# Weight panels split into a high and a low part: cast and subtract in two halves of 1024 columns instead of one whole of 2048

**Profile.** How to read it: one execution, slowest core, us unless ns; L and a number is a source line. 1 busy time by engine, 2 the same in 40 slices (tenths; PEclk the granted TensorE clock), 3 DMA queues, 4 the chain that set the end, 5 groups by cost and what they waited for, 6 DMA issues and landing times.

```text
span 2478.8 us, 33735 instructions
## 1 busy us (share of the span) xinstructions
PE 2404.5 (97%) x12328; PEld 2040.3 (82%) x12328; DVE 1529.2 (62%) x1573; ACT 1145.2 (46%) x1189; POOL 39.5 (2%) x41
## 2 busy tenths in 40 slices
PE   6999999999999999999989999999999999999997
PEld 5878887888888888888778788877888888888885
DVE  5565657476666666644556657474766666665455
ACT  3445435354445445444444554353445455454433
POOL 0000001000000000000010000010000000000000
PEclk9999999999999999999989999999999999999998
DMA  7544465555555555555555445655655555555552
GB/s 238 187 155 152 155 222 187 188 202 187 186 186 188 189 190 193 188 189 200 170 166 187 153 141 163 226 188 187 203 186 186 187 190 191 191 186 189 196 193 102
DMA packets 168451, 456.32 MB, mean 184 GB/s; under 512 B 7544, under 2 KB 11928, under 8 KB 149168
## 3 DMA queue, kind: packets, MB, share of 16 engines
q1 hardware_dynamic: 165536, 440.58, 53.0%
q0 software_dynamic: 2832, 14.67, 1.6%
HBM read 453.12 MB, written 2.10 MB: 184 GB/s over the span
## 4 chain that ended last, share of the span: by engine, by line
PE 91%; issue 3%; DVE 3%; ACT 1%; DMA 1%; POOL 0%; SPq 0%; DVEq 0%; ACTq 0%; POOLq 0%
PE ps L1054 49%; PE ps L1026 26%; PE ps L1032 14%; PE ps L1073 1%; ACT w_hi L419 1%; DMA raw<-in_w_in 1%; PE ps L1202 0%; PE ps L1173 0%; DVE xt L681 0%; DVE xt L705 0%; PE ps L1146 0%; DVE xt L709 0%; DVE scratch L780 0%; DVE xt L706 0%; POOL xt L366 0%
## 5 line engine op out<-in xcount | busy, mean ns | idle before, releaser
L657 DVE TENSOR_TENSOR w_lo<-raw,w_hi 128x2048 fp32r<-128x2048 f32 x416 | 953.5, 2292 | 880.7 <-ACT w_hi L419 878.9
L419 ACT CAST w_hi<-raw 128x2048 fp32r<-128x2048 f32 x416 | 795.2, 1912 | 1241.0 <-PE ps L1054 752.2
L1054 PE MATMUL ps<-w_hi,xT 128*128 128x512 f32 (+1 forms) x3840 | 1172.5, 387 | 0.0
L1054 PEld LDWEIGHTS ps<-w_hi,xT 128*128 128x128 f32 x3840 | 721.4, 189 | 143.8
L1054 PE MATMUL ps<-w_lo,xT 128*128 128x512 f32 (+1 forms) x1920 | 751.3, 391 | 9.7 <-DVE xT L663 8.5
L1026 PE MATMUL ps<-xT,w_hi 128*128 128x512 f32 x2816 | 673.8, 391 | 4.0 <-ACT w_hi L419 4.0
L1026 PEld LDWEIGHTS ps<-xT,w_hi 128*128 128x128 f32 x2816 | 518.5, 189 | 105.2 <-ACT w_hi L419 4.8
L1054 PEld LDWEIGHTS ps<-w_lo,xT 128*128 128x128 f32 x1920 | 363.5, 189 | 88.1 <-issue 11.2
L1032 PEld LDWEIGHTS ps<-xT,w_lo 128*128 128x128 f32 x2816 | 361.0, 191 | 13.7
L1032 PE MATMUL ps<-xT,w_lo 128*128 128x256 f32 x2816 | 365.3, 283 | 0.0
L946 DVE SCALAR_TENSOR_TENSOR work<-scratch,small,work 128x254 f32 (+3 forms) x176 | 76.9, 479 | 6.0 <-DVE work L946 0.2
(11 more groups left out here) (127 smaller groups left out, 778.6 us busy)
## 6 DMA issues: line engine op xcount, KB each, us to landing
raw<-in_w_ffn_up SPq DMA_DIRECT2D x176, 1024.0 KB, 5.1
raw<-in_w_ffn_down SPq DMA_DIRECT2D x88, 1024.0 KB, 4.8
raw<-in_w_in SPq DMA_DIRECT2D x84, 1024.0 KB, 5.0
raw<-in_w_out SPq DMA_DIRECT2D x32, 1024.0 KB, 5.5
raw<-in_w_ple_gate SPq DMA_DIRECT2D x32, 1024.0 KB, 4.9
vec<-in_ln_g POOLq DMA_DIRECT2D x4, 1024.0 KB, 6.8
vec<-in_ln_b POOLq DMA_DIRECT2D x4, 1024.0 KB, 6.0
raw<-in_w_ple_proj SPq DMA_DIRECT2D x4, 1024.0 KB, 4.8
```

The costliest lines, as they stand in the source:

```text
L419: nc.scalar.copy(w_hi[:, at % SPLIT_SLOTS, :], raw[:, at % RAW_SLOTS, :]).then_inc(hi_split, 1)
L657: tt(w_lo[:, at % SPLIT_SLOTS, :], raw[:, at % RAW_SLOTS, :], w_hi[:, at % SPLIT_SLOTS, :].bitcast(F32), ALU.subtract).then_inc(panels_spl ...
L1054: done = mm(bank, x, w, start=first and n == 0, stop=last and n == 2)
```

**Timings so far.**

- time, median of three (lowest, highest): 2476.83 us (2476.77, 2479.84)
- profiled execution, its own time: 2480.49 us
- its span in the trace: 2478.8 us
- TensorE matmul, busy: 2404.5 us, 97%
- VectorE, busy: 1529.2 us, 62%
- ScalarE, busy: 1145.2 us, 46%
- chain that ended last: TensorE 91%, issue 3%, VectorE 3%, ScalarE 1%, DMA 1%
- mean granted clock of TensorE: 0.989

**Reference program.**

```python
for i in range(DEPTH):                       # 2
    proj = x @ w_in[i]                       # 2048 x 5376
    ...                                      # rotary, retention, windowed attention
    mix = concat([ret, att]) @ w_out[i]      # 2048 x 2048
    x = layer_norm(DEEPNORM_ALPHA * x + mix, ln1_g[i], ln1_b[i])
    h = causal_depthwise_conv(x @ w_ffn_up[i], ffn_conv_w[i], ffn_conv_b[i])   # 2048 x 11264
    gate, up = split(h, 2)
    ffn = (silu(gate) * up) @ w_ffn_down[i]  # 5632 x 2048
    ple = (p[i] @ w_ple_proj[i]) * sigmoid(x @ w_ple_gate[i] + b_ple_gate[i])
    x = layer_norm(DEEPNORM_ALPHA * x + ffn + ple, ln2_g[i], ln2_b[i])
```

**Change tried.** Each panel is cast by two instructions of 1024 columns, each of which raises `hi_split`. VectorE waits for each half and subtracts it; only the second subtraction raises `panels_split`. The up-projection's wait on `hi_split` asks for both halves, and every count of `hi_split` is doubled.

```diff
+PANEL_HALVES = (slice(0, PANEL // 2), slice(PANEL // 2, PANEL))
...
                 act.wait_ge(panels_used, layered(l, PANELS, at + 1) + i * step)
-                nc.scalar.copy(w_hi[:, at % SPLIT_SLOTS, :], raw[:, at % RAW_SLOTS, :]).then_inc(hi_split, 1)
+                for cols in PANEL_HALVES:
+                    nc.scalar.copy(w_hi[:, at % SPLIT_SLOTS, cols], raw[:, at % RAW_SLOTS, cols]).then_inc(hi_split, 1)
...
-                dve.wait_ge(hi_split, layered(l, PANELS, at + 1) + i * step)
-                tt(w_lo[:, at % SPLIT_SLOTS, :], raw[:, at % RAW_SLOTS, :],
-                   w_hi[:, at % SPLIT_SLOTS, :].bitcast(F32), ALU.subtract).then_inc(panels_split, 1)
+                for half, cols in enumerate(PANEL_HALVES):
+                    dve.wait_ge(hi_split, layered(l, 2 * PANELS, 2 * at + half + 1) + i * (2 * step))
+                    last = tt(w_lo[:, at % SPLIT_SLOTS, cols], raw[:, at % RAW_SLOTS, cols],
+                              w_hi[:, at % SPLIT_SLOTS, cols].bitcast(F32), ALU.subtract)
+                last.then_inc(panels_split, 1)
...
-                pe.wait_ge(hi_split, layered(l, PANELS, at + 1) + i * UP_BODY)
+                pe.wait_ge(hi_split, layered(l, 2 * PANELS, 2 * at + 2) + i * (2 * UP_BODY))
```

**Estimate beforehand.** TensorE was taken to bound the kernel, with pairs ready 1.26 us early; shorter waits less about 1 us back sum to a gain of 1 to 2 us, so 2475.5 us, between 2471.5 and 2480.

**Effect.** Run time went down by 0.55%.

The changed kernel takes 2464.99 us (median of six runs, 2464.24 to 2466.31), the kernel before 2479.78 us (six runs, 2476.77 to 2480.22): a ratio of 0.9945, 95% interval 0.9932 to 0.9957. That is 14.8 us faster, 0.6%. The prediction was 2475.5 us in a range of 2471.5 to 2480, a gain of 1 to 2 us on the 2476.83 us of the first three runs. The two profiled executions differ by 15.9 us (2478.8 and 2462.9 us of span).

The account below looks back on a forecast made before the run.

Parts of the forecast that it names:

- the durations and the waits for w_lo: Each panel: half cast 1.05 us, half subtraction near 1.225, pair some 0.7 us sooner; most of TensorE's 1.9 us w_lo waits go.
- Nearly all of that only widens the slack: Panel pairs: ending some 0.7 us sooner mostly lengthens the time they are ready before TensorE asks, gaining almost nothing.
- small terms that come to 1 to 2 us: w_lo waits (most of 1.9 us) and perhaps 1 us per layer's beginning gained, about 1 us back at up-projection and first norm.
- The slack of 1.26 us: Panel matmuls on TensorE take 5.46 us, cast plus subtraction 4.20 us, so the pair is ready about 1.26 us early.
- the wait at the start of the up-projection grows by 0.19 us: Start of the up-projection: the two waits for w_hi grow by 0.19 us each, since two half casts take longer.
- the first norm takes back part of the gain: First norm of each layer: subtractions inside it grow by 0.16 us each, part of about 1 us back.
- The rival of the prediction: Crowded attention panels: engines reading raw and w_hi at once slow each other, about 2488 us; slower by over 0.2%: chance 0.08.

**Why the prediction was wrong.**

**The main cause.** Most of the gain comes from VectorE's other work that stands behind the subtraction in its queue: about 10.8 of the 15.9 us between the two profiled executions. The largest part, 8.1 us, lies in the attention steps. There VectorE subtracts the low part, rotates and makes the softmax division in program order, and TensorE waits for the division. The overlapped halves end the subtraction 0.78 us sooner (3.44 us after the start of the cast instead of 4.22), the division ends as much sooner, and the attention steps of each layer take 281.4 us instead of 285.4. With whole panels and the division merely moved ahead of the subtraction and the rotation, the same steps took 281.3 us and the kernel 6.0 us less than before. With halves in these steps alone they took 281.4 us, with halves everywhere else 285.8. With halves but no overlap they took 286.7 us, and the kernel 5.7 us more.

**Right: the durations and the waits for w_lo.** Forecast were 1.05 us for half a cast, about 1.225 us for half a subtraction and a pair that ends some 0.7 us sooner; measured were 1.050, 1.221 and 0.78 us. Two halves back to back cost 1.99 and 2.36 us, a little less than twice one. Of TensorE's 1.9 us of waits for w_lo, most of which were forecast to go, 1.2 went.

**Wrong: "Nearly all of that only widens the slack".** This is the step that failed: the prediction gave the 0.7 us by which a pair ends sooner no worth on the path to the end, but for small terms that come to 1 to 2 us. The slack of 1.26 us was that of w_lo: a panel's 5.46 us of matmuls less the 4.20 us of cast and subtraction. It was taken for the slack of VectorE. But in five or six steps of each layer 2.4 to 4.2 us of other VectorE work, up to the end of the division, follow the subtraction before TensorE gets what it needs, and there the slack was already negative. TensorE's list of waits, from which the waits for w_lo and w_hi were taken, had the line of the division in it: 8 waits and 6.0 us, more than the two others together. The prediction put it at nothing and gave no reason; the division touches no weight.

**Wrong: the wait at the start of the up-projection grows by 0.19 us.** It fell from 2.0 to 1.2 us in both layers. The profile named the cast, and the cast got longer; but TensorE started 2.83 to 2.90 us after VectorE began to add the gate's bias in all eight traces of this case, and in three of them 0.7 to 0.8 us before the named cast was over. Halving the one panel in front of that addition made the stretch 0.72 us shorter in each layer and the kernel 3.1 us faster.

**Half wrong: the first norm takes back part of the gain.** The prediction had each subtraction inside it 0.16 us longer. Two half subtractions did cost more there, 2.36 us for 2.29. But VectorE waited there for the cast of the norm's second panel, 1.06 us before and 0.19 after, and the norm's reciprocal stands behind that panel's subtraction. Cast and subtraction took 4.22 us there before (392.52 to 396.74) and 3.42 us after (386.06 to 389.48). Reciprocal, and the transposes that wait for the norm, before and after (timeline, layer 1):

```profile
396.66 0.16 DVE L702 RECIPROCAL small<-small 128x1 f32<-128x1 f32 x1
...
404.79 1.97 PE L1073 MATMUL ps<-ident,xt 128*128 128x128 f32 x16 [2.25 <-DVE xt L706]
```

```profile
389.40 0.16 DVE L706 RECIPROCAL small<-small 128x1 f32<-128x1 f32 x1
...
397.52 1.96 PE L1077 MATMUL ps<-ident,xt 128*128 128x128 f32 x16 [2.24 <-DVE xt L710]
```

From the start of the second part of the output projection the reciprocal stands at 70.84 us before and at 70.12 after, the transposes at 78.97 and 78.24 (78.97 and 78.25 in layer 2). In the kernel that halves only the first panel of the up-projection, the transposes stand at 79.01. So of the 1.37 us by which the stretch to the up-projection became shorter in layer 1 (1.35 in layer 2), 0.73 come from the norm and the rest from the start of the up-projection. No run halves the norm's panels alone.

**Missing: TensorE's clock.** In the kernel before, the first matmuls of layer 1's up-projection were granted 0.56 of the full clock over 3.9 us, those of layer 2 1.00; after, both had 1.00. Up to the wait ahead of the slow ones TensorE had been busy without a break and at 1.00 (490.00 to 500.47 us). Of the two levels, 1.2 and 2.4 GHz, the lower one cost 1.6 us there (5.49 us for 16 matmuls instead of 3.90).

```profile
502.46:506.36 3.90, 3.90 (x10) 3.14 (x11) 3.90 (x3) 3.25 (x3) 0.53 (x1) 0.56 0.50 187
1731.47:1735.37 3.90, 3.90 (x18) 3.25 (x19) 3.90 (x3) 3.26 (x3) 0.53 (x1) 1.00 0.62 219
```

(Stretch, its length, busy time of PE, PEld, DVE, ACT and POOL, granted clock, DMA share, GB/s; kernel before.) Of the ten such starts in the traces with waits of 2.0 to 2.3 us (eight behind a whole subtraction, two behind halves without overlap), six were at half clock for most of these matmuls (0.56 to 0.68 over the first 3.9 us); of the six with the overlapped halves, and waits of 1.2 to 1.3 us, none. If it is the longer wait that brings the half clock, a saving of 0.8 us in a wait can be worth 2.4. This is also the likeliest reason why halves in the attention steps alone and everywhere else alone gave 5.4 and 4.6 us, and 14.8 together. With one whole panel per layer put back in front of that addition the kernel gained 9.7 us instead of 14.8; but for the executions that were only timed no clock by stretch is on record, so it stays likely and no more.

**The rival of the prediction did not come.** It had the two engines slow each other when both read the panel at once. Half a subtraction took 1221 ns with the overlap and without it, half a cast 1050 and 1049 ns, and a tensor operation of that size on other data 1225 ns.

The Trainium skill states the general rule in Perfetto Trace Analysis, section Optimizing Scalar/DVE Operations: "If Scalar/Vector aren't saturated, but are causing bubbles on other engines, breaking up instructions may allow work to be completed sooner." The traces agree: VectorE was busy for 62% and ScalarE for 46% of the span, and the pair ended 0.78 us sooner. They add that the pieces alone do not do it, since halves without overlap cost 5.7 us.

Open: about 3.5 of the 15.9 us lie mostly around the layers' first panels. There the stretch of 96 small matmuls took 14.25 and 14.05 us before, at a granted clock of 0.80 and 0.81, and 13.14 and 13.26 after, at 0.88 and 0.87. Its length goes with the clock and not with the halves: with halves in these same panels another kernel took 14.01 and 14.45 us at 0.82 and 0.79, and one with whole panels there 13.69 and 13.04 at 0.84 and 0.89. Another 1.4 us lie ahead of the kernel's first such matmul (25.72 us before, 24.34 after). These parts are not shown to belong to the change.

**What to carry to other kernels.**

When an instruction on a side engine gets shorter, ask what stands behind it in that engine's queue and who waits for that, not only who reads its result. Read every line of the waits of the engine that bounds the kernel, with those that name tensors the change does not touch. Where such a wait is found, moving the awaited work ahead of the long instruction may do as much as cutting the instruction up: here one moved call made the attention steps as short as the halves did.

**What was not expected of the hardware.**

Two halved panels of 416 were worth 3.1 us. The shorter waits behind them are 1.4 us of it; the rest is probably the clock, for after these waits TensorE's first matmuls were sometimes granted about half of it (0.56 over 3.9 us before, 1.00 after the change). The Trainium skill, TensorE: Matmul & The Clock Gate, section Part 1: The HAM clock gate, says that activity releases the throttle. The trace of the kernel before agrees at its start: 0.50 from the first panel's matmul at 25.72 to 31.20 us, and 1.00 in the attention steps that follow.

The name that a profile gives to a wait for several semaphores can be wrong by the whole wait: the cast named at the start of the up-projection ended 0.05 us before TensorE's start in the kernel before and 0.80 us after it in the changed one.
